# Block 1's attentions: one PSUM bank per head for the first 512 turned keys, the rest of both heads turned and copied a step later

## What was changed

In a turn, the first 512 keys of head 0 go to bank 4 and those of head 1 to bank 5, and each head is copied as soon as it is turned. Keys over 512 of both heads (1 tile each at 640 keys, 2 each at 768) are turned by `turn_rest` into bank 4 at the head of TensorE's next step, ahead of the scores, once head 0's first 512 keys are copied out, and one copy of both heads (`copy_rest`) at the head of ScalarE's step brings them back. Bank 6 is left free. Outputs of block 1's pairs are written to `z` rather than to `hL` and `hC`, and their high and low halves change places; the unused parameter `beside` goes.

```diff
...
@@ -1490,7 +1492,13 @@
 
 
             n = len(pairs)
-            T_AT, O_AT = 2048, 3584 + 384
+            T_AT, O_AT = 4, 3584 + 384
+
+            def both_rooms(i):
+                return probs[:, i % 3]
+
+            def room(i, e):
+                return both_rooms(i)[:, e, :]
 
             def scores_at(i, e):
                 return e * 1024 + (i % 2 * BANK if pairs[i]["keys"] <= BANK else 0)
@@ -1511,15 +1519,13 @@
                     return min(n, i + 1 + (small == [True, True]))
                 return range(count(i - 1) if i else 0, count(i)) if i < n else ()
 
-            def turned_at(i, e):
-                return T_AT + e * pairs[i]["keys"]
+            def rest(i):
+                return max(pairs[i]["keys"] - BANK, 0)
+
+            def rests(i):
+                return sum(rest(m) > 0 for m in range(i))
 
             with nc.Block() as block:
-                @block.sync
-                def _(sync):
-                    for part in beside:
-                        part.sync_parts(sync)
-
                 @block.tensor
                 def _(pe):
                     def scores(i):
@@ -1539,43 +1545,49 @@
                             mm.then_inc(scores_in.sem, 2)
 
                     def turn(j):
-                        pair = pairs[j]
-                        tiles = pair["keys"] // P
+                        tiles = min(pairs[j]["keys"], BANK) // P
                         for e in range(2):
                             pe.wait_ge(probs_out.sem, probs_out.at(2 * j + e + 1))
                             if j:
 
-                                pe.wait_ge(turned_out.sem, turned_out.at(2 * j))
+                                pe.wait_ge(turned_out.sem, turned_out.at(2 * j - 1 + e))
+                            if e == 0 and rests(j):
+                                pe.wait_ge(rest_out.sem, rest_out.at(rests(j)))
                             for m in range(tiles):
-                                to = turned_at(j, e) + m * P
-                                mm = pe.transpose(ps[:, to:to + P], probs[:, j % 3, e, m * P:m * P + P], con("ident"))
+                                to = (T_AT + e) * BANK + m * P
+                                mm = pe.transpose(ps[:, to:to + P], room(j, e)[:, m * P:m * P + P], con("ident"))
                             mm.then_inc(turned_in.sem, 1)
+
+                    def turn_rest(j):
+
+                        pe.wait_ge(turned_out.sem, turned_out.at(2 * j + 1))
+                        for e in range(2):
+                            for m in range(rest(j) // P):
+                                to = T_AT * BANK + e * rest(j) + m * P
+                                mm = pe.transpose(ps[:, to:to + P], room(j, e)[:, BANK + m * P:BANK + m * P + P], con("ident"))
+                        mm.then_inc(rest_in.sem, 1)
 
                     def values(j):
                         pair = pairs[j]
                         pe.wait_ge(turned_out.sem, turned_out.at(2 * j + 2))
-                        if beside:
-                            pe.wait_ge(heads_out.sem, heads_out.at(j + 1))
-                        elif j:
+                        if rest(j):
+                            pe.wait_ge(rest_out.sem, rest_out.at(rests(j + 1)))
+                        if j:
                             pe.wait_ge(heads_copied.sem, heads_copied.at(j))
                         tiles = pair["keys"] // P
                         for m in range(tiles):
                             for e in range(2):
                                 mm = pe.matmul(ps[e * HD:e * HD + HD, O_AT:O_AT + P], pair["values"][e][m],
-                                               probs[:, j % 3, e, m * P:m * P + P], start=(m == 0 and not beside),
-                                               stop=(m == tiles - 1), skip_group_check=bool(beside))
+                                               room(j, e)[:, m * P:m * P + P], start=(m == 0), stop=(m == tiles - 1))
                         mm.then_inc(heads_in.sem, 1)
 
                     for i in range(n + 2):
+                        if 0 <= i - 2 < n and rest(i - 2):
+                            turn_rest(i - 2)
                         for m in begun(i):
                             scores(m)
                         if 0 <= i - 1 < n:
                             turn(i - 1)
-                        for part in beside:
-                            if part.busy(i):
-
-                                pe.wait_ge(heads_out.sem, heads_out.at(max(i - 2, 0) + 1))
-                            part.tensor_parts(pe, i)
                         if 0 <= i - 2 < n:
                             values(i - 2)
 
@@ -1603,7 +1615,7 @@
                             chain_v.link(dve, dve.tensor_tensor(st[:, 4:6], st[:, 4:6], st[:, 6:8], ALU.add))
                         chain_v.link(dve, dve.reciprocal(st[:, 4:6], st[:, 4:6]))
                         for e in range(2):
-                            p = probs[:, j % 3, e, 0:pair["keys"]]
+                            p = room(j, e)[:, 0:pair["keys"]]
                             dve.tensor_scalar(p, p, st[:, 4 + e:5 + e], None, ALU.mult).then_inc(probs_out.sem, 1)
 
                     for i in range(n + 3):
...
                 @block.scalar
                 def _(act):
                     def copy(j, e):
-                        keys = pairs[j]["keys"]
-                        act.wait_ge(turned_in.sem, turned_in.at(2 * j + 2))
-                        act.activation(probs[:, j % 3, e, 0:keys], ps[:, turned_at(j, e):turned_at(j, e) + keys],
-                                       ACT.Copy).then_inc(turned_out.sem, 1)
+                        keys = min(pairs[j]["keys"], BANK)
+                        act.wait_ge(turned_in.sem, turned_in.at(2 * j + e + 1))
+                        act.activation(room(j, e)[:, 0:keys], bank(T_AT + e, keys), ACT.Copy).then_inc(turned_out.sem, 1)
+
+                    def copy_rest(j):
+                        act.wait_ge(rest_in.sem, rest_in.at(rests(j + 1)))
+                        act.activation(both_rooms(j)[:, :, BANK:BANK + rest(j)],
+                                       bank(T_AT, 2 * rest(j)).rearrange("p (e t) -> p e t", e=2), ACT.Copy).then_inc(rest_out.sem, 1)
 
                     def exponent(i, e):
                         pair, st = pairs[i], stat[:, 8 * (i % 4):8 * (i % 4) + 8]
@@ -1631,7 +1645,7 @@
                         act.wait_ge(max_out.sem, max_out.at(2 * i + e + 1))
                         if i >= 3:
                             act.wait_ge(heads_in.sem, heads_in.at(i - 2))
-                        act.activation(probs[:, i % 3, e, 0:keys], ps[:, scores_at(i, e):scores_at(i, e) + keys],
+                        act.activation(room(i, e)[:, 0:keys], ps[:, scores_at(i, e):scores_at(i, e) + keys],
                                        ACT.Exp, bias=st[:, 2 + e:3 + e], scale=-1.0,
                                        accum_out=st[:, 4 + e:5 + e]).then_inc(exp_out.sem, 1)
 
@@ -1645,12 +1659,9 @@
                         act.wait_ge(heads_in.sem, heads_in.at(j + 1))
                         return act.activation(pairs[j]["y"], ps[:, O_AT:O_AT + P], ACT.Copy)
 
...
                     for i in range(n + 2):
+                        if 0 <= i - 2 < n and rest(i - 2):
+                            copy_rest(i - 2)
                         if i < n:
                             exponent(i, 0)
                             exponent(i, 1)
...
@@ -1714,21 +1719,22 @@
                     keys = w + C + len(after) * P
                     first = 0 if n else P
                     pairs.append({"scores": scores, "mask": con("mask_band")[:, first:first + keys], "keys": keys,
-                                  "wide": False, "sink": sink, "y": hL[:, pair, n * P:n * P + P], "halves": (z_r[:, Z_QA + pair, n * P:n * P + P], loL[:, pair, n * P:n * P + P]),
+                                  "wide": False, "sink": sink, "y": z[:, Z_QA + pair, n * P:n * P + P],
+                                  "halves": (loL[:, pair, n * P:n * P + P], z_r[:, Z_QA + pair, n * P:n * P + P]),
                                   "values": [v_of(0, e, near + ctx_tiles + after) for e in range(2)]})
                     pairs.append({"scores": [[(z[r, Z_QB + pair, n * P:n * P + P], z[r, Z_KB, 0:S], 0, S),
                                               (z[r, Z_QB + pair, n * P:n * P + P], z[r, Z_KB, S:T], S, C)] for r in halves],
-                                  "mask": None, "keys": T, "wide": False, "sink": None, "y": hL[:, 4 + pair, n * P:n * P + P],
-                                  "halves": (z_r[:, Z_QB + pair, n * P:n * P + P], loL[:, 4 + pair, n * P:n * P + P]),
+                                  "mask": None, "keys": T, "wide": False, "sink": None, "y": z[:, Z_QB + pair, n * P:n * P + P],
+                                  "halves": (loL[:, 4 + pair, n * P:n * P + P], z_r[:, Z_QB + pair, n * P:n * P + P]),
```

(30 more changed lines are left out.)

## The program it belongs to

```python
def first_block(x, ctx, ...):
    for l in range(DEPTH):                       # DEPTH = 2
        ...                                      # norm, modulation, input projection
        ya = window_attention_latent(apply_rope(qa, cos, sin), apply_rope(ka, cos, sin), va, kac, vac, sink_a[l])
        yb = full_attention_latent(apply_rope(qb, cos, sin), apply_rope(kb, cos, sin), vb, kbc, vbc)
        x = x + gt1 * merge_branches(ya, yb, ga, gb, w_proj_a[l], w_proj_b[l], w_out[l])
        ...                                      # SwiGLU; in layer 0 also the context's own attentions

def window_attention_latent(q, k, v, kc, vc, sink):
    # 4 blocks of 128 queries; keys: the block, its neighbours and 256 context keys (512 or 640 in all)
    s_win = jnp.einsum('bnqhgd,bnkhd->bnhgqk', qb, kw).astype(jnp.float32) * scale
    s_win = jnp.where(valid[None, :, None, None], s_win, NEG_INF)
    s_ctx = jnp.einsum('bnqhgd,bkhd->bnhgqk', qb, kc).astype(jnp.float32) * scale
    p = softmax_with_sink(jnp.concatenate([s_win, s_ctx], axis=-1), sink.reshape(N_KV_A, G)).astype(v.dtype)
    return (jnp.einsum('bnhgqk,bnkhd->bnqhgd', p[..., :3 * BLOCK], vw)
            + jnp.einsum('bnhgqc,bchd->bnqhgd', p[..., 3 * BLOCK:], vc)).reshape(B, S, Q_A)

def full_attention_latent(q, k, v, kc, vc):
    # 4 blocks of 128 queries over all 512 + 256 = 768 keys
    s = jnp.einsum('bqhgd,bkhd->bhgqk', qblk, kall).astype(jnp.float32) * scale
    p = jax.nn.softmax(s, axis=-1).astype(vall.dtype)
    return jnp.einsum('bhgqk,bkhd->bqhgd', p, vall)
```

## Where the time went without the edit

| | before |
|---|---|
| median of 3 runs | 3453.82 us (3453.39 to 3454.66) |
| the profiled execution: its time, its span | 3448.93 us, 3447.0 us |
| TensorE matmul busy, whole span | 3302.1 us (96%) |
| VectorE / ScalarE busy, whole span | 1772.4 us (51%) / 1203.7 us (35%) |
| layer 0 latents, 380 to 400 us: TensorE / VectorE / ScalarE busy | 18.66 / 13.42 / 15.81 of 20.00 us |
| layer 0 context pairs, 440 to 460 us: the same | 19.66 / 17.02 / 19.42 of 20.00 us |
| granted TensorE clock in both stretches | 1.00 |

### One profiled run, no edit

The page is one execution under the profiler, slowest core; times in us unless marked ns, Lnnn a source line. Parts: engine busy times, 40 slices in busy tenths (PEclk is TensorE's granted clock), DMA queues, the critical chain, the costliest instruction groups (busy, mean ns, idle before and its releaser), DMA issues. The chain is left out here.

```text
span 3447.0 us, 49601 instructions
## 1 busy us (share of the span) xinstructions
PE 3302.1 (96%) x20432; PEld 2649.0 (77%) x20432; DVE 1772.4 (51%) x2736; ACT 1203.7 (35%) x2054; POOL 446.6 (13%) x477
## 2 busy tenths in 40 slices
PE   6999999999999999999999999999999998899998
PEld 4887778788888787776887877667888777578886
DVE  5875657664232456655323357654443385744433
ACT  3214762321131222763223333353332333532322
POOL 0211112000000021104500133120000022200000
PEclk9999999999999999999999999999999999999999
DMA  6420013354111121012222221012222220122222
GB/s 243 147 99 19 2 56 135 135 183 141 62 68 68 58 83 68 2 50 93 94 92 97 99 86 56 26 49 92 92 94 103 98 86 3 38 91 92 98 98 80
DMA packets 78265, 290.66 MB, mean 84 GB/s; under 512 B 8672, under 2 KB 9056, under 8 KB 77280
## 3 DMA queue, kind: packets, MB, share of 16 engines
q1 hardware_dynamic: 78048, 287.55, 23.6%
HBM read 285.42 MB, written 2.10 MB: 83 GB/s over the span
## 5 line engine op out<-in xcount | busy, mean ns | idle before, releaser
L459 DVE TENSOR_TENSOR w_low<-ring,w_high 128x1024 fp32r<-128x1024 f32 x418 | 526.9, 1261 | 1348.9 <-ACT w_high L456 1348.2
L494 PE MATMUL ps<-arena_r,w_high 128*128 128x512 f32 x3568 | 1146.1, 386 | 11.2 <-PEq L1517 9.2
L456 ACT ACTIVATE w_high<-ring 128x1024 fp32r<-128x1024 f32 x418 | 442.8, 1060 | 1516.0 <-PE ps L494 1506.9
L494 PEld LDWEIGHTS ps<-arena_r,w_high 128*128 128x128 f32 x3568 | 647.4, 188 | 162.8 <-issue 14.1
L494 PE MATMUL ps<-low,w_high 128*128 128x512 f32 (+1 forms) x2448 | 764.1, 361 | 0.0
L494 PE MATMUL ps<-high,w_high 128*128 128x512 f32 x2368 | 736.4, 361 | 16.2 <-DVE low L992 8.1
L494 PE MATMUL ps<-high,w_low 128*128 128x512 f32 x2368 | 730.8, 359 | 0.0
L494 PE MATMUL ps<-arena_r,w_low 128*128 128x512 f32 (+1 forms) x1456 | 546.5, 388 | 0.0
L494 PEld LDWEIGHTS ps<-high,w_high 128*128 128x128 f32 x2368 | 394.9, 188 | 96.4 <-issue 12.2
L494 PEld LDWEIGHTS ps<-low,w_high 128*128 128x128 f32 x2448 | 411.4, 189 | 74.6 <-issue 0.2
L494 PEld LDWEIGHTS ps<-high,w_low 128*128 128x128 f32 x2368 | 394.9, 188 | 70.4 <-issue 1.0
(11 more groups left out here) (353 smaller groups left out, 2902.5 us busy)
## 6 DMA issues: line engine op xcount, KB each, us to landing
ring<-in_weights SPq DMA_DIRECT2D x428, 512.0 KB, 3.2
arena<-in_ada_rows SPq DMA_DIRECT2D x80, 512.0 KB, 3.9
arena<-in_ada SPq DMA_DIRECT2D x16, 512.0 KB, 15.5
arena<-in_cond_rows SPq DMA_DIRECT2D x3, 1024.0 KB, 5.5
xL<-in_x SPq DMA_DIRECT2D x1, 2048.0 KB, 9.8
out<-xL SPq DMA_DIRECT2D x4, 512.0 KB, 2.7
low_f<-in_low_rank SPq DMA_DIRECT2D x3, 512.0 KB, 4.3
const<-in_const SPq DMA_DIRECT2D x1, 1104.0 KB, 5.2
```

Of the source, the lines that this page charges most:

```text
L456: act.activation(w_high[:, slot, :], ring[:, place, :], ACT.Copy).then_inc(unit_high.sem, 1)
L459: dve.tensor_tensor(w_low[:, slot, :], ring[:, place, :], w_high[:, slot, :].bitcast(F32), ALU.subtract).then_inc(unit_free.sem, 1)
L494: mm = pe.matmul(bank(4 * (t % 2) + 2 * p + s, width), w, g.split[k][s][x], start=(n == 0 and m == 0), stop=(n == len(part) - 1 and m == 2))
```

## A guess before measuring

The prediction took the loop of scores, maxima and exponents, lengthened by head 0's copy and the rest's turn, as the bound: 32 x 1.25 + 16 x 0.7 = 51 us, less 2 or 3, giving 3503 us, between 3482 and 3525.

## Timing with the edit

Change in run time: +1.3%.

| | before | after |
|---|---|---|
| median | 3453.61 us (3453.23 to 3454.66, 4 runs) | 3499.45 us (3497.74 to 3502.49, 4 runs) |
| ratio | 1 | 1.0133, 95% interval 1.0116 to 1.0151 |
| the profiled execution: its time, its span | 3448.93, 3447.0 us | 3502.49, 3500.5 us |
| block 1's attention, layer 0: first scores to last values | 289.4 to 465.2: 175.8 us | 291.0 to 493.5: 202.5 us |
| the same, layer 1 | 1360.5 to 1506.5: 146.0 us | 1389.9 to 1561.2: 171.3 us |

The kernel is 1.3% slower: 46 us. Block 1's two attentions grew by 26.7 and 25.3 us, block 2's two shrank by 1.9 and 1.8 us, together +48.3 us. The two profiled spans differ by 53.5 us, 8 us more than the medians: the execution profiled before (3448.93 us) lies 4.7 us under its median and the one profiled after is the slowest of its four, 3.0 us over its own.

A forecast was written before the change was run, and what follows sets the result against it.

The forecast's parts named there:

- a loop through three engines: Pairs of over 512 keys: scores, maxima and exponents wait in turn, nearly as long as TensorE's work, about 93% busy.
- The size: Scores start 1.3 us later for a full pair, 0.7 us later behind a window pair of 640 keys; total 3503 us.
- Two terms: Ahead of a full pair's scores: a hand-over between engines about 0.15 us, four transposes about 0.4 us.
- The forecast sum: Delays of the scores over both layers: 32 x 1.25 + 16 x 0.7 = 51 us.
- the extra ScalarE copy fits in idle time: ScalarE, pairs of over 512 keys: the additional copy fits in the engine's idle time.
- earlier copies of head 0 in short pairs and in block 2, and shorter turns, may return 2 or 3 us: Short pairs and block 2: copying head 0 earlier, and shorter turns, may return 2 or 3 us.
- The way to the other side: Scores have slack; TensorE's wait before a turn for the previous pair's copies binds; bank per head gives 3447 us; faster: 0.06.

## Looking back

### Why the prediction was right

The main cause of the 46 us (3453.61 to 3499.45 us) is one new wait that sits in the loop of scores, maxima and exponents. TensorE works in order, and the changed kernel puts the turn of the rest ahead of the scores; the rest goes to bank 4, so it waits until ScalarE has copied head 0's first 512 keys out of that bank. That copy comes after the exponents that would have released the scores. Two opposite edits show it. A wait for the copy of head 0 ahead of the scores, added to the kernel before and nothing else, made it 34 us slower (3486.64 us). Taking it out of the changed kernel, with the rest in the bank that was left free, brought the time to 3445.80 us; with the rest in that bank but the wait kept it was still 3496.58 us.

**That a loop through three engines is nearly as long as TensorE's work.** Right. The scores of a pair wait for the exponents of the pair before, the maxima for the scores, the exponents for the maxima. In the kernel before, TensorE was busy for 111.74 of 120 us at 300 to 420 us; after the change for 95.86 us, at about the same work per pair. Already before, TensorE waited there for exponents ahead of the scores in 16 places, 5.1 us in all, so the scores had next to no slack. The busy share alone would have hidden this: an engine busy for 93% can be one short delay away from being bound by a wait. The Trainium skill, Perfetto Trace Analysis, section Optimization Strategy, says to look for the gaps of the most contended engine and for the semaphore behind them. In this case's trace the gaps of TensorE ahead of the rest's turn sum to 27.0 us in layer 0, in 24 places, all ended by the copy of head 0. That this is nearly the 26.7 us by which that layer's attention grew is in part chance: the kernel before had gaps too. Of the 26.7 us TensorE's idle time makes up 21.7 (15.1 to 36.8 us), and 5.0 are busy time (160.71 to 165.74 us) for the same matmuls; how much of that is the rest's transposes standing as a group of their own, and how much the clock at the start, is not shown.

**The size.** Two terms were slightly off, in opposite directions. The prediction put the scores of a full pair 1.17 us behind the start of the copy (0.60 for the copy, 0.15 for a hand-over, 0.42 for four transposes) and those of a window pair 0.96 us. The trace after shows 1.22 and 1.02 us. Four transposes hold the scores for 0.58 us (388.95 to 389.53) and not 0.42 us, since the scores' weight load shows 0.17 us of issue between the transposes and the scores; the hand-over was smaller, about 0.04 us (the copy of 0.60 us starts at 388.31, the transposes at 388.95 us). Measured from one pair's scores to the next, the delay is 1.11 to 1.35 us for a full pair (forecast 1.25) and 0.73 or 0.74 us for a window pair with a rest ahead (forecast 0.7). The forecast sum, 32 full pairs and 16 window pairs, was 51 us; block 1's two attentions grew by 52.0 us. The total was forecast as 49 us, 51 less 2 or 3. It was 46 us by the medians, and 48.3 us in the attentions of the profiled executions.

**How it divides.** The wait alone cost 34.5 us in the two attentions, with copies of 768 and 640 keys (0.80 and 0.71 us). The changed kernel copies only 512 keys first (0.60 us): 32 x 0.20 + 16 x 0.11 = 8 us less; and it adds the transposes in the loop: 32 x 0.58 + 16 x 0.37 = 24 us. 34.5 - 8 + 24 is 50.5 us, beside 52.0 us. The division is an estimate from these rows; only the wait's own share was run.

**That the extra ScalarE copy fits in idle time.** Right. With three copies for each long pair, and the wait gone, the time was 3445.80 us, no slower than before. The outputs' new place is cleared by the same run.

**That earlier copies of head 0 in short pairs and in block 2, and shorter turns, may return 2 or 3 us.** Right in kind for block 2: block 2's attentions took 43.1 us each instead of 45.0 and 44.9, 3.7 us together. It comes with the bank per head and the copy of head 0 that no longer waits for head 1: the kernel before with only the wait added keeps 44.9 us, and all three variants of the changed kernel have 43.1 us. In block 2's layer 0 ScalarE's waits for the turns fell from 10.4 to 7.2 us; no run isolates this part. In block 1 nothing of it is seen; there ScalarE had hardly waited for the turns before either (0.6 us in one place of layer 1, none in layer 0).

**The way to the other side** was that TensorE's wait ahead of a turn, for both copies of the pair before, binds, so that a bank per head would give 3447 us. The row cited for it, 0.21 us at 382.77 us, was misread: it names VectorE's scaling as what ended the wait, and not a copy. Waits of a turn for a copy came to 1.0 us in 4 places of the whole layer 0 and to 2.2 us in 4 places of layer 1. So there was nearly nothing to free, and the scores had no slack of 1.2 us. With the wait gone the kernel does reach 3445.80 us, 0.18% under the kernel before (ratio 0.9972 to 0.9992), but with no sign of that way: block 1's attentions are then not seen to be shorter (178.4 and 147.2 us against 175.8 and 146.0). Of the 6.7 us between the medians, 3.7 are block 2's, and where the rest lies, about 3 us, stays open. The profiles cannot tell, since the execution profiled without the wait took 3450.02 us, the longest of its ten, and the one profiled of the kernel before took 3448.93 us, as short as the shortest of its others.

**The shared bank.** The wait for head 0's copy was needed only because the rest writes into the bank that this copy reads. The rest even takes the columns that head 0's turned keys lay in, so they would be lost without the wait. The Trainium skill, PSUM — Partial Sum Buffer, section PSUM bank collisions raise a hardware error, says that semaphores should guard PSUM by bank and quadrant, or simply by bank, and not by address. No run here shows a collision, and here the address alone asks for the same wait. What the runs show is the price of sharing the bank: for each pair of over 512 keys TensorE waited 0.56 or 0.78 us for the rest's copy when the rest was turned behind the scores (3472.21 us), and 0.97 to 1.57 us for head 0's copy in the middle of the attention when it was turned ahead of them (3499.45 us). With the rest in the free bank neither wait is needed (3445.80 us).

### What to carry to other kernels

Before work is put at the head of an in-order engine's step, ask what it waits for and what waits behind it: a short turn (0.44 to 0.66 us) that needs a copy made after the exponents delayed the scores that needed only the exponents, and nearly all of each delay came back (0.73 to 1.35 us a pair), because the chain of scores, maxima and exponents left next to no slack. A bank saved by letting two stages share it can be paid for by the later stage's wait; here the bank left free was worth 51 us (3496.58 against 3445.80 us) as soon as it let one wait go. To test such a cause cheaply, add the suspected wait by itself to the old kernel, and take it alone out of the new one.

### What the runs showed that was not expected

TensorE's clock came up later at the start of layer 0's attention: from 300 to 310 us the granted clock was 1.00 before and 0.79 after the change, where TensorE was busy for 9.27 and 8.34 us of the 10; it was 1.00 from 310 us on in both. The granted clock from 300 to 310 us was under 1.00 in the four variants too: 0.84 with the wait alone and with the rest behind the scores, 0.81 with the free bank and the wait kept, and 0.72 with the wait gone, where the loss is gone as well. So it came up late whether the kernel was slower or not, and there is only one profile of the kernel before to compare. Layer 0 lost 1.4 us more than layer 1 (26.7 against 25.3 us); that the clock made this difference is only argued.
